# A finalize cut into three deferred stages, and a reciprocal moved from VectorE to ScalarE

## The chip, the cores and the metric

The kernel runs on all 8 cores of one Trainium2 chip. Each core takes 2 of the 16 sequences and works through them one after the other, with no exchange between cores. The metric is the device time in microseconds (us) of the slowest core. Inside a core five engines run their own in-order instruction queues and meet through semaphores: TensorE (PE, matmuls), VectorE (DVE, elementwise work), ScalarE (ACT, table functions), GpSimd (POOL) and SyncE (SP), which here only issue transfers.

## The reference, cut to what matters

One decoder layer on x of 16 x 2048 x 1024: RMSNorm, an input projection, 8 heads of block-sparse attention ("moba", head width 64, three selected key blocks of 256 and the own block), 4 heads of differential attention ("diff"), a gated merge, an output projection, then a SwiGLU FFN. The two places that the change touches are the ends of the two attentions. A moba head ends in a softmax division:

```
p = softmax(concat(lp, lo))          # masked logits, ALiBi
out = p @ v                          # per head, 64 wide
```

A diff head takes the difference of two softmaxes and normalises the result:

```
a  = softmax(q1 k1) - lam * softmax(q2 k2)
yb = a @ v                           # 128 wide
yb = rms_norm(yb, diff_subln_g, 1e-5) * (1 - lam_init)
```

## The kernel before, in words

Per sequence the program runs these stages in order: norm and transpose of x into `hT`; a loop over 8 attention groups, which fills `yT`; the merge with the two gates; the output projection; the FFN in two halves. Barriers of all engines stand between attention, merge and FFN.

Groups 0 to 3 of the attention loop are moba, two heads each; groups 4 to 7 are diff, one head with two maps each. In both, the queries are cut into 4 chunks of 512 (c = 0 to 3), and chunk c runs over its 4c + 4 causal key tiles of 128. One key tile (for diff, one key tile of one map) is an item. `attention` issues for item i: the score matmul of item i + 1 (`qk`, L536, with the causal mask added by L540 on the diagonal), the exponential of item i on ACT (L550, into one of four `pbf` buffers), and then the probability-times-value matmuls of item i on PE (L556; called PV below). There are two score banks in PSUM, so `qk` is never more than one item ahead. A moba head has 40 items with one PV matmul each; its V carries columns of ones, so the softmax sums fall out in the other 64 rows of the same bank (3 or 4 in turn). A diff head has 80 items, the two maps in turn, with two PV matmuls each: values into bank 3 or 4, and ones, giving the sums, into bank 5 or 6.

After the last key tile of a chunk `finalize` is called, between the PV of that item and the `qk` of the next but one. For moba it takes the reciprocal of the sums on DVE (L579) and multiplies (L601 or L606) into `yT`. For diff it is one chain: Ln and Exp on ACT (L575, L576) give the reciprocal of the first sums, DVE multiplies (L631); the same for the second map (L634); DVE subtracts (L636), ACT squares (L639), PE sums the squares with a matmul of ones (L641), DVE adds the epsilon (L643), ACT takes Ln and Exp (L645, L646), DVE multiplies into `yT` (L648). All of it shares one set of scratch buffers and one dependency record, `dfb`, and it is issued in one go, so every ACT instruction of it stands in ACT's queue ahead of the exponential of the next item.

The projections of the next group are the filler: `prep_units` is a generator, and `attention` takes one unit from it after every third item of a moba head and every sixth of a diff head. A group's first unit only loads weights; eight units then hold 8 matmuls each (L435, L446), four hold 32 small ones (L461), and for a moba group ten short units follow that compute the block gate (L487, L490 on DVE, L497 on PE, L503 on DVE, L509 on PE, L515 on DVE). Thus the gate of the next group always runs beside the second head of a moba group. Each unit's PSUM result is copied out by DVE; `pbank` gives the units two banks, 2 and 7, in turn. After the attention of a group what is left of the generator is run out.

Every operation is issued through `S.op` or `S.group`, which add a wait for the last writer of each buffer read, and for the last writer and all readers of each buffer written. Two operations that write parts of what one record stands for are ordered by it.

Of the kernel before, what the change touches and what calls it, by code (L numbers as in the profile page):

```python
# [219 lines left out]
def build(nseq=2, debug=False):  # L220
# [138 lines left out]
    for seq in range(nseq):  # L359
# [26 lines left out]
        dT1 = ar.alloc("dT1", [128, 512], F32)  # L386
        dT2 = ar.alloc("dT2", [128, 512], F32)
        dY = ar.alloc("dY", [128, 512], F32)
        dSQ = ar.alloc("dSQ", [128, 512], BF16)
        dRS = ar.alloc("dRS", [128, 512], F32)  # L390
# [28 lines left out]

        pbk = {"i": 0}  # L420

        def pbank():
# [100 lines left out]
        def attention(items, finalize, filler, every):
            n = len(items)
# [41 lines left out]
            for i in range(n):  # L566
                if i + 1 < n:
                    qk(i + 1)
                ex_pv(i)
                if filler is not None and i % every == every - 1:  # L570
                    next(filler, None)

        def recip(out_ap, in_ap, scr_ap, reads, wb_, on_act=False):
            if on_act:
                S.op("act", lambda e: e.activation(out=scr_ap, in_=in_ap, func=AF.Ln), reads=reads, writes=[wb_])  # L575
                S.op("act", lambda e: e.activation(out=out_ap, in_=scr_ap, func=AF.Exp, scale=-1.0),  # L576
                     reads=[wb_], writes=[wb_])
            else:
                S.op("dve", lambda e: e.reciprocal(out=out_ap, in_=in_ap), reads=reads, writes=[wb_])  # L579

        def run_moba(g, filler):
            sl = g % 2
            for hx in range(2):
                items = []
                for c in range(4):
                    nk = 4 * c + 4
                    bank = 3 + ((hx * 4 + c) % 2)
                    lap_of = (lambda kt: VV[sl][:, kt, 0:128]) if hx == 0 else (lambda kt: VV[sl][:, kt, 64:192])
                    for kt in range(nk):
# [4 lines left out]
                def fin(it, hx=hx):
                    bank, c = it["bank"], it["c"]
                    cs = slice(c * 512, (c + 1) * 512)
                    rb, rbb = rbuf[c % 2], rbufb[c % 2]
                    rs_ = rscr[c % 2]
                    if hx == 0:
                        recip(rb[0:64, :], ps[64:128, bank, :], rs_[0:64, :], [PB[bank]], rbb)  # L600
                        S.op("dve", lambda e: e.tensor_tensor(out=yT[0:64, g, cs], in0=ps[0:64, bank, :],  # L601
                                                              in1=rb[0:64, :], op=ALU.mult),
                             reads=[PB[bank], rbb], writes=[yTb])
                    else:
                        recip(rb[64:128, :], ps[0:64, bank, :], rs_[64:128, :], [PB[bank]], rbb)
# [4 lines left out]

        def run_diff(g, filler):
# [13 lines left out]
            def fin(it):  # L625
                if it["mp"] == 0:
                    return
                c = it["c"]
# [7 lines left out]
                S.op("dve", lambda e: e.scalar_tensor_tensor(out=dY[:], in0=dT2[:], scalar=neglam[:, 0:1], in1=dT1[:],  # L636
                                                             op0=ALU.mult, op1=ALU.add),
                     reads=[dfb, cb], writes=[dfb])
                S.op("act", lambda e: e.activation(out=dSQ[:], in_=dY[:], func=AF.Square), reads=[dfb], writes=[dfb])  # L639
                bank = pbank()  # L640
                S.group("pe", [lambda e: e.matmul(ps[:, bank, :], lhsT=ones_bf[:], rhs=dSQ[:], start=True, stop=True)],  # L641
                        reads=[dfb, cb], writes=[PB[bank]])
                S.op("dve", lambda e: e.tensor_scalar(out=dRS[:], in0=ps[:, bank, :], scalar1=1.0 / 128, scalar2=1e-5,  # L643
                                                      op0=ALU.mult, op1=ALU.add), reads=[PB[bank]], writes=[dfb])
                S.op("act", lambda e: e.activation(out=dRS[:], in_=dRS[:], func=AF.Ln), reads=[dfb], writes=[dfb])  # L645
                S.op("act", lambda e: e.activation(out=dRS[:], in_=dRS[:], func=AF.Exp, scale=-0.5),  # L646
                     reads=[dfb], writes=[dfb])
# [202 lines left out]
```

How the kernel before makes its waits and increments, by code:

```python
    def _wait(self, E, deps):  # L57
        for key, n in deps.items():
            if key == ("c", "pe") and E.name == "pe":
                continue
            if E.seen.get(key, 0) >= n:
                continue
            E.eng.wait_ge(self.semof[key], n)
            E.seen[key] = n
# [28 lines left out]
    def op(self, engname, fn, reads=(), writes=()):  # L93
        E = self.E[engname]
        self._wait(E, self._deps(reads, writes))
        ins = fn(E.eng)
        E.cnt += 1
        ins.then_inc(E.sem, 1)
        ev = (("c", engname), E.cnt)
        self._mark(ev, reads, writes)
        return ev
# [1 line left out]
    def group(self, engname, fns, reads=(), writes=()):  # L103
        E = self.E[engname]
        self._wait(E, self._deps(reads, writes))
        ins = None
        for fn in fns:
            ins = fn(E.eng)
        E.cnt += 1
        ins.then_inc(E.sem, 1)
        ev = (("c", engname), E.cnt)
        self._mark(ev, reads, writes)
        return ev
# [1 line left out]
    def dma(self, q, out, in_, reads=(), writes=()):  # L115
        E = self.E[q]
        i = self.dnext[q]
        self.dnext[q] = (i + 1) % len(self.dsem[q])
        slot = self.dsem[q][i]
        key = ("d", q, i)
        deps = self._deps(reads, writes)
        if slot[1] > 0 and deps.get(key, 0) < slot[1]:
            deps[key] = slot[1]
        self._wait(E, deps)
        E.eng.dma_start(out=out, in_=in_).then_inc(slot[0], 16)
        slot[1] += 16
        ev = (key, slot[1])
        self._mark(ev, reads, writes)
        return ev
```

## Time and profile before

| what | value |
|---|---|
| median of 2 runs | 3920.19 us (3916.91 to 3923.46) |
| the profiled execution | 3920.34 us, span of its slowest core 3919.2 us |
| busy, share of the span | PE 71%, DVE 33%, ACT 32%, PE weight loads 31%, POOL 5% |
| the two moba stages | 195.5 to 575 us and 2150 to 2530 us |
| the two diff stages | 575 to 1076 us and 2530 to 2999 us |

A timeline row gives the start in us, the duration in us, the engine, the line, the operation and its tiles; "x2" means two of a kind in a row merged into one row, and the bracket at its end is the idle time of the engine just before, with the instruction that ended it. The end of a matmul is modelled: 0.38 us is shown for a 512-column matmul in the stretches where the granted clock is 1.00 and 0.63 us where it is 0.50, while the next one starts earlier than that. The granted clock of 1.00 is 2.4 GHz, 0.50 is 1.2 GHz.

### The profile page before, as it was taken

What the parts mean: (1) busy time and instruction counts of PE and PEld (TensorE: products, weight loads), DVE (VectorE), ACT (ScalarE), POOL (GpSimd) and SP (SyncE); (2) the same over time, 40 slices, a digit from 0 to 9 for tenths busy, and PEclk for the clock granted to TensorE, in tenths of its full rate; (3) what the DMA queues carried; (4) which work ended last, traced back from release to release, by engine and by line L of the source; (5) the groups of instructions that cost most, each with busy time, mean ns of one, the idle gap of its engine ahead of it and who ended that gap; (6) DMA issues with size and microseconds to landing.
All of it is one profiled execution on the core that took longest, in us unless ns stands there. A gap on an engine that the chain in (4) does not pass through costs nothing.

```text
span 3919.2 us, 43297 instructions; the slowest of 8 cores (3901.7 to 3919.2 us)
## 1 busy us (share of the span) xinstructions
PE 2781.1 (71%) x13664; PEld 1224.6 (31%) x13664; DVE 1305.3 (33%) x1849; ACT 1269.8 (32%) x2526; POOL 189.6 (5%) x230
## 2 busy tenths in 40 slices
PE   0388887676499439949914777777665984599598
PEld 0233333233144114424412333332332431244244
DVE  3456652222033411222244666522211343112212
ACT  2244444444422221121122444444453222211211
POOL 0000000000010011001000000000000100110010
PEclk9877778788799869979956777898877997799799
DMA  3200010000142576326132000000002436562361
GB/s 72 52 9 11 12 14 1 11 4 1 21 56 33 165 130 76 65 66 78 46 87 46 11 11 12 12 6 6 3 1 35 50 68 183 86 74 61 70 76 44
DMA packets 227052, 182.32 MB, mean 47 GB/s; under 512 B 106384, under 2 KB 196624, under 8 KB 226832
## 3 DMA queue, kind: packets, MB, share of 16 engines
q0 software_dynamic: 199712, 87.05, 18.7%
q1 hardware_dynamic: 27120, 92.50, 7.3%
q8 instruction: 118, 1.93, 0.2%
q14 instruction: 102, 0.84, 0.1%
HBM read 233.00 MB, written 33.55 MB: 68 GB/s over the span
## 4 chain that ended last, share of the span: by engine, by line
PE 55%; DMA 13%; ACT 11%; DVE 11%; issue 9%; ACTq 0%; DVEq 0%; SPq 0%; POOL 0%; POOLq 0%
PE ps L556 9%; PE ps L815 8%; PE ps L797 7%; PE ps L800 7%; ACT pbf L550 6%; PE ps L536 5%; PE ps L435 4%; DMA xin<-x 3%; PE ps L461 3%; PE ps L446 3%; DMA Wd<-w_down 3%; PE ps L712 2%; PE ps L715 2%; DMA wgu<-w_gate 2%; DVE rbuf L579 2%
## 5 line engine op out<-in xcount | busy, mean ns | idle before, releaser
L550 ACT ACTIVATE pbf<-ps 128x512 bf16<-128x512 f32 (+3 forms) x1280 | 665.0, 533 | 850.4 <-PE ps L536 433.8
L556 PE MATMUL ps<-pbf,vv 128*128 128x512 bf16 (+3 forms) x1280 | 519.5, 406 | 201.1 <-ACT pbf L550 171.5
L536 PE MATMUL ps<-qk,qk 80*128 80x512 bf16 (+3 forms) x1280 | 527.3, 415 | 0.0
L332 PE MATMUL ps<-ident,hn 128*128 128x128 bf16 x512 | 64.7, 306 | 468.8 <-DVE ss L324 405.2
L797 PE MATMUL ps<-h2T,wgu 128*128 128x512 bf16 x1408 | 344.0, 389 | 50.3 <-DMA wgu<-w_up 45.2
L800 PE MATMUL ps<-h2T,wgu 128*128 128x512 bf16 x1408 | 336.8, 382 | 0.0
L556 PEld LDWEIGHTS ps<-pbf,vv 128*128 128x128 bf16 x1280 | 130.0, 102 | 587.0 <-issue 564.9
L806 DVE TENSOR_TENSOR actT<-ps,sg 128x512 bf16<-128x512 f32 x176 | 121.8, 692 | 562.3 <-PE ps L800 546.2
L815 PE MATMUL ps<-Wd,actT 128*128 128x512 bf16 x1408 | 304.5, 379 | 5.1 <-DVE ss L342 5.1
L804 ACT ACTIVATE sg<-ps 128x512 f32<-128x512 f32 x176 | 105.2, 598 | 541.9 <-PE ps L797 541.8
L579 DVE RECIPROCAL rbuf<-ps 64x512 f32<-64x512 f32 x64 | 214.7, 3354 | 95.6 <-PE ps L556 94.9
L556 PE MATMUL ps<-pbf,ones 128*128 128x512 bf16 (+3 forms) x640 | 241.9, 378 | 0.0
L797 PEld LDWEIGHTS ps<-h2T,wgu 128*128 128x128 bf16 x1408 | 139.1, 99 | 224.9 <-issue 67.5
L332 PEld LDWEIGHTS ps<-ident,hn 128*128 128x128 bf16 x512 | 49.5, 137 | 484.9 <-issue 484.9
L344 ACT ACTIVATE junk<-ps 128x512 bf16<-128x512 f32 x128 | 76.5, 597 | 359.2 <-DVE ss L342 190.1
L800 PEld LDWEIGHTS ps<-h2T,wgu 128*128 128x128 bf16 x1408 | 139.3, 99 | 171.1 <-issue 9.1
L815 PEld LDWEIGHTS ps<-Wd,actT 128*128 128x128 bf16 x1408 | 137.5, 98 | 172.1 <-issue 6.9
L739 PE MATMUL ps<-woT,mT 128*128 128x512 bf16 x512 | 131.8, 417 | 62.2 <-DVE tst L351 55.7
L536 PEld LDWEIGHTS ps<-qk,qk 80*128 80x128 bf16 x1280 | 134.7, 105 | 122.5 <-issue 54.9
L435 PE MATMUL ps<-hT,wsl 128*128 128x512 bf16 x512 | 153.4, 453 | 2.5 <-ACT hT L335 2.5
L641 PE MATMUL ps<-dSQ,ones 128*128 128x512 bf16 x32 | 18.7, 585 | 180.0 <-ACT dSQ L639 180.0
L722 DVE TENSOR_TENSOR ta<-ps,sa 128x512 f32<-128x512 f32 x64 | 44.3, 692 | 254.2 <-ACT sb L720 224.0
(91 smaller groups left out, 2932.1 us busy)
## 6 DMA issues: line engine op xcount, KB each, us to landing
xin<-x SPq DMA_DIRECT2D x64, 512.0 KB, 4.1
wgu<-w_gate POOLq DMA_DIRECT2D x44, 512.0 KB, 5.8
wgu<-w_up POOLq DMA_DIRECT2D x44, 512.0 KB, 6.0
x1s<-tst SPq DMA_DIRECT2D x32, 512.0 KB, 2.9
X<-x1s SPq DMA_DIRECT2D x32, 512.0 KB, 9.4
y<-tst SPq DMA_DIRECT2D x32, 512.0 KB, 2.6
wsl<-w_in POOLq DMA_DIRECT2D x48, 256.0 KB, 4.4
Wd<-w_down POOLq DMA_DIRECT2D x22, 512.0 KB, 5.3
```

The costliest lines, as they stand in the source:

```text
L435: S.group("pe", [(lambda e, kc=kc: e.matmul(ps[:, bank, :], lhsT=w[:, kc, 0:128], rhs=hT[:, kc, cs], start=(kc == 0), stop=(kc == 7))) for ...
L446: S.group("pe", [(lambda e, kc=kc: e.matmul(ps[:, bank, :], lhsT=w[:, kc, 128:256], rhs=hT[:, kc, cs], start=(kc == 0), stop=(kc == 7))) f ...
L461: fns.append(lambda e, i=i, tt=tt, kc=kc: e.matmul(ps[:, bank, i * 128:(i + 1) * 128], lhsT=hT[:, kc, tt * 128:(tt + 1) * 128], rhs=w[:, k ...
L536: fns = [lambda e: e.matmul(ps[:, sbank, col0:512], lhsT=it["k"][0:80, kt * 128:(kt + 1) * 128], rhs=it["q"][0:80, c * 512 + col0:(c + 1) ...
L550: S.op("act", lambda e: e.activation(out=PBF[pi][:, col0:512], in_=ps[:, sbank, col0:512], func=AF.Exp), reads=[PB[sbank]], writes=[PBFb[pi]])
L556: fns.append(lambda e, bank=bank, lap=lap: e.matmul(ps[:, bank, col0:512], lhsT=lap, rhs=PBF[pi][:, col0:512], start=(it["kt"] == 0), stop ...
L579: S.op("dve", lambda e: e.reciprocal(out=out_ap, in_=in_ap), reads=reads, writes=[wb_])
L739: S.group("pe", [(lambda e, kc=kc: e.matmul(ps[:, banks[hf], :], lhsT=mT[:, kc, ts_], rhs=woT[:, kc, hf * 512:(hf + 1) * 512], start=(kc = ...
L797: S.group("pe", [(lambda e, kc=kc: e.matmul(ps[:, b0, :], lhsT=wg[:, kc, fi * 128:(fi + 1) * 128], rhs=h2T[:, kc, cs], start=(kc == 0), st ...
L800: S.group("pe", [(lambda e, kc=kc: e.matmul(ps[:, b0 + 1, :], lhsT=wg[:, kc, 256 + fi * 128:256 + (fi + 1) * 128], rhs=h2T[:, kc, cs], sta ...
L806: S.op("dve", lambda e: e.tensor_tensor(out=actT[:, f, cs], in0=ps[:, b0 + 1, :], in1=SG[k2][:], op=ALU.mult), reads=[PB[b0 + 1], SGb[k2]] ...
L815: S.group("pe", [(lambda e, f=f: e.matmul(ps[:, banks[hf], :], lhsT=actT[:, f, t8 * 128:(t8 + 1) * 128], rhs=Wd[:, f, hf * 512:(hf + 1) * ...
```

## The change

Three things change. The reciprocal of moba becomes Ln and Exp on ACT. The chain of diff becomes a first part, issued at the chunk's end, that takes the two Ln and copies the two value banks out of PSUM, and two stages put on a list `pending`: `stage_b` is issued two items later, `stage_c` two items after that (`run_pending` is called after each item, ahead of the filler). The scratch buffers are doubled, with one record `fb` for each set. At the end of a group, after the filler, what is pending is issued at once. Third, the filler units of the moba groups rotate over four banks, 2, 7, 5 and 6.

```diff
-        dR = ar.alloc("dR", [128, 512], F32)
...
-        dfb = Buf("dfin")
+        dL1 = [ar.alloc("dL1", [128, 512], F32) for _ in range(2)]
...
+        dfb = [Buf("dfin") for _ in range(2)]
...
         def pbank():
             pbk["i"] += 1
-            return (2, 7)[pbk["i"] % 2]
+            st = pbk["set"]
+            return st[pbk["i"] % len(st)]
...
+        def run_pending(flush=False):
+            while True:
+                ready = None
+                for ent in pending:
+                    if flush or ent[0] <= 0:
+                        ready = ent
+                        break
+                if ready is None:
+                    break
+                pending.remove(ready)
+                ready[1]()
+            for ent in pending:
+                ent[0] -= 1
...
                 ex_pv(i)
+                run_pending()
                 if filler is not None and i % every == every - 1:
                     next(filler, None)
...
-                        recip(rb[0:64, :], ps[64:128, bank, :], rs_[0:64, :], [PB[bank]], rbb)
+                        recip(rb[0:64, :], ps[64:128, bank, :], rs_[0:64, :], [PB[bank]], rbb, on_act=True)
...
+                S.op("act", lambda e: e.activation(out=L1[:], in_=ps[:, 5, :], func=AF.Ln), reads=[PB[5]], writes=[fb])
+                S.op("dve", lambda e: e.tensor_copy(out=O1[:], in_=ps[:, 3, :]), reads=[PB[3]], writes=[fb])
+                S.op("act", lambda e: e.activation(out=L2[:], in_=ps[:, 6, :], func=AF.Ln), reads=[PB[6]], writes=[fb])
+                S.op("dve", lambda e: e.tensor_copy(out=O2[:], in_=ps[:, 4, :]), reads=[PB[4]], writes=[fb])
+
+                def stage_b():
+                    S.op("act", lambda e: e.activation(out=L1[:], in_=L1[:], func=AF.Exp, scale=-1.0),
+                         reads=[fb], writes=[fb])
+                    S.op("act", lambda e: e.activation(out=L2[:], in_=L2[:], func=AF.Exp, scale=-1.0),
+                         reads=[fb], writes=[fb])
+                    S.op("dve", lambda e: e.tensor_tensor(out=O1[:], in0=O1[:], in1=L1[:], op=ALU.mult),
+                         reads=[fb], writes=[fb])
+                    S.op("dve", lambda e: e.tensor_tensor(out=O2[:], in0=O2[:], in1=L2[:], op=ALU.mult),
+                         reads=[fb], writes=[fb])
+                    S.op("dve", lambda e: e.scalar_tensor_tensor(out=O1[:], in0=O2[:], scalar=neglam[:, 0:1],
+                                                                 in1=O1[:], op0=ALU.mult, op1=ALU.add),
+                         reads=[fb, cb], writes=[fb])
+                    S.op("act", lambda e: e.activation(out=SQ[:], in_=O1[:], func=AF.Square), reads=[fb], writes=[fb])
+                    defer(2, stage_c)
+
+                def stage_c():
+                    bank = pbank()
+                    S.group("pe", [lambda e: e.matmul(ps[:, bank, :], lhsT=ones_bf[:], rhs=SQ[:], start=True,
+                                                      stop=True)], reads=[fb, cb], writes=[PB[bank]])
...
+                    S.op("act", lambda e: e.activation(out=RS[:], in_=RS[:], func=AF.Ln), reads=[fb], writes=[fb])
+                    S.op("act", lambda e: e.activation(out=RS[:], in_=RS[:], func=AF.Exp, scale=-0.5),
+                         reads=[fb], writes=[fb])
...
+                defer(2, stage_b)
...
+            run_pending(flush=True)
```

The lines of `attention` move from L536, L550 and L556 to L557, L571 and L577.

ACT at the end of the first chunk of the first diff head, before (L550 is the exponential of an item, L575 and L576 are Ln and Exp of the sums, L639 the square, L645 and L646 Ln and Exp of the norm):

```order
L550 ACTIVATE pbf_105<-ps 128x128
L550 ACTIVATE pbf_106<-ps 128x128
L575 ACTIVATE dRS_122<-ps 128x512
L576 ACTIVATE dR_117<-dRS_122 128x512
L575 ACTIVATE dRS_122<-ps 128x512
L576 ACTIVATE dR_117<-dRS_122 128x512
L639 ACTIVATE dSQ_121<-dY_120 128x512
L645 ACTIVATE dRS_122<-dRS_122 128x512
L646 ACTIVATE dRS_122<-dRS_122 128x512
L550 ACTIVATE pbf_103<-ps 128x512
```

The same place in the change (L571 is the exponential of an item, L655 and L657 are the two Ln, L661 to L672 `stage_b`, L682 and L683 `stage_c`):

```order
L571 ACTIVATE pbf_106<-ps 128x128
L655 ACTIVATE dL_50_117<-ps 128x512
L657 ACTIVATE dL_52_119<-ps 128x512
L571 ACTIVATE pbf_103<-ps 128x512
L571 ACTIVATE pbf_104<-ps 128x512
L661 ACTIVATE dL_50_117<-dL_50_117 128x512
L663 ACTIVATE dL_52_119<-dL_52_119 128x512
L672 ACTIVATE dSQ_125<-dO_54_121 128x512
L571 ACTIVATE pbf_105<-ps 128x512
L571 ACTIVATE pbf_106<-ps 128x512
L682 ACTIVATE dRS_127<-dRS_127 128x512
L683 ACTIVATE dRS_127<-dRS_127 128x512
```

Seven instructions in a row became 2, 3 and 2, with two exponentials of items between them; their number is the same.

ACT at the end of the first chunk of the first moba head, before and then in the change (L597 and L598 are the Ln and Exp of `recip`):

```order
L550 ACTIVATE pbf_105<-ps 128x256
L550 ACTIVATE pbf_106<-ps 128x128
L550 ACTIVATE pbf_103<-ps 128x512
L550 ACTIVATE pbf_104<-ps 128x512
L550 ACTIVATE pbf_105<-ps 128x512
```

```order
L571 ACTIVATE pbf_105<-ps 128x256
L571 ACTIVATE pbf_106<-ps 128x128
L597 ACTIVATE rscr_113<-ps 64x512
L598 ACTIVATE rbuf_115<-rscr_113 64x512
L571 ACTIVATE pbf_103<-ps 128x512
```

Two instructions that read the bank of the chunk just ended now stand ahead of the next chunk's first exponential; DVE loses L579 at the same place and keeps the multiplication.

PE at the end of the first chunk of the first diff head, before and then in the change (L641 and L677 are the matmul of ones on the squares, L438 a filler unit):

```order
L556 MATMUL ps<-pbf_106,vv_99 128x128
L556 MATMUL ps<-pbf_106,ones_45 128x128
L641 MATMUL ps<-dSQ_121,ones_45 128x512
L536 MATMUL ps<-qk_92,qk_94 128x512
L556 MATMUL ps<-pbf_103,vv_99 128x512
```

```order
L577 MATMUL ps<-pbf_106,vv_99 128x512
L577 MATMUL ps<-pbf_106,ones_45 128x512
L677 MATMUL ps<-dSQ_125,ones_45 128x512
L438 MATMUL ps<-hT_88,wsl_102 128x512 x8
L557 MATMUL ps<-qk_92,qk_94 128x512
```

The matmul of ones moved from directly behind the chunk's last PV (128 columns) to behind the PV of the fourth item after it (512 columns), where at this chunk the filler unit follows.

## Rows read from the trace of the kernel before

**Rows 1.** Stretches, sequence 1: engine busy us (instructions), granted clock, DMA share, GB/s.
```profile
195.50:575.00 379.50, 310.60 (x1551) 124.86 (x1551) 226.86 (x246) 162.46 (x316) 10.48 (x12) 0.74 0.10 11
575.00:1076.00 501.00, 323.64 (x1691) 138.89 (x1689) 102.51 (x142) 237.26 (x436) 6.62 (x8) 0.81 0.05 8
```

**Rows 2.** Waits, moba of sequence 1: waiter, releaser, us in total, times, longest.
```profile
PE ps L509 <- DVE ind L503: 12.6, 7, 2.1
...
PE ps L497 <- DVE diffw L490: 10.8, 5, 3.4
...
PE ps L556 <- DVE yT L601: 7.9, 4, 2.0
...
PE ps L497 <- DVE qk L515: 5.8, 3, 1.9
```

**Rows 3.** Timeline, end of a moba chunk without a filler, clock 0.50.
```profile
552.00 0.31 PE L556 MATMUL ps<-pbf,vv 128*128 128x128 bf16 x1
...
552.36 1.13 ACT L550 ACTIVATE pbf<-ps 128x512 bf16<-128x512 f32 x2 [0.67 <-PE ps L556]
552.42 3.35 DVE L579 RECIPROCAL rbuf<-ps 64x512 f32<-64x512 f32 x1 [2.48 <-PE ps L556]
```

**Rows 4.** Timeline, end of a moba chunk with a filler unit, clock 1.00.
```profile
209.45 1.89 PE L435 MATMUL ps<-hT,wsl 128*128 128x512 bf16 x8
209.70 0.60 ACT L550 ACTIVATE pbf<-ps 128x512 bf16<-128x512 f32 x1 [0.61 <-PE ps L556]
```

**Rows 5.** Timeline, a gate matmul and items of a moba second head.
```profile
253.94 0.60 PE L497 MATMUL ps<-qk,diffw 64*64 64x512 bf16 x1 [3.39 <-DVE diffw L490]
...
269.49 0.60 ACT L550 ACTIVATE pbf<-ps 128x512 bf16<-128x512 f32 x1 [0.26 <-PE ps L536]
...
270.54 0.60 ACT L550 ACTIVATE pbf<-ps 128x512 bf16<-128x512 f32 x1 [0.46 <-PE ps L536]
```

**Rows 6.** Timeline, end of the first chunk of the first diff head.
```profile
586.99 0.59 ACT L575 ACTIVATE dRS<-ps 128x512 f32<-128x512 f32 x1
...
587.67 0.63 ACT L576 ACTIVATE dR<-dRS 128x512 f32<-128x512 f32 x1
588.41 0.69 DVE L631 TENSOR_TENSOR dT<-ps,dR 128x512 f32<-128x512 f32 x1 [6.42 <-ACT dR L576]
...
591.41 0.75 DVE L636 SCALAR_TENSOR_TENSOR dY<-dT,neglam,dT 128x512 f32<-128x512 f32 x1
592.25 0.63 ACT L639 ACTIVATE dSQ<-dY 128x512 bf16<-128x512 f32 x1 [1.74 <-DVE dY L636]
...
593.03 0.59 PE L641 MATMUL ps<-dSQ,ones 128*128 128x512 bf16 x1 [5.52 <-ACT dSQ L639]
...
593.79 0.69 DVE L643 TENSOR_SCALAR dRS<-ps 128x512 f32<-128x512 f32 x1 [1.63 <-PE ps L641]
...
595.84 1.07 ACT L550 ACTIVATE pbf<-ps 128x512 bf16<-128x512 f32 x2
```

**Rows 7.** Groups by line: us busy, mean ns, then idle before and its releasers.
```profile
L727 DVE TENSOR_TENSOR mT<-ta,tb 128x512 bf16<-128x512 f32 x64 | 44.3, 693 | 6.6
...
L472 DVE CAST vv<-ps 128x512 bf16<-128x512 f32 x32 | 22.1, 692 | 163.7 <-PE ps L461 124.9 <-PE ps L540 33.5 <-PE ps L556 5.3
```

**Rows 8.** Timeline, diff items after that chunk end: low clock, then high.
```profile
599.48 0.60 ACT L550 ACTIVATE pbf<-ps 128x512 bf16<-128x512 f32 x1 [0.68 <-PE ps L536]
...
605.99 1.31 ACT L550 ACTIVATE pbf<-ps 128x512 bf16<-128x512 f32 x2 [0.45 <-PE ps L536]
```

**Rows 9.** Stretches behind that chunk end, columns as in rows 1.
```profile
593.03:603.50 10.47, 7.84 (x20) 2.51 (x21) 1.44 (x2) 4.03 (x7) 0.00 (x0) 0.54 0.00 0
603.50:613.98 10.48, 9.18 (x52) 4.19 (x50) 2.75 (x4) 5.14 (x12) 0.00 (x0) 1.00 0.00 0
```

**Rows 10.** Timeline, end of the second chunk of that head, with a filler unit.
```profile
620.51 3.24 PE L435 MATMUL ps<-hT,wsl 128*128 128x512 bf16 x8
...
622.93 0.58 ACT L550 ACTIVATE pbf<-ps 128x512 bf16<-128x512 f32 x1
...
623.59 0.38 PE L536 MATMUL ps<-qk,qk 80*128 80x512 bf16 x1
```

More of the change, by code:

```diff
@@ L384, in build @@
         rbufb = [Buf("rbuf") for _ in range(2)]
-        dR = ar.alloc("dR", [128, 512], F32)
[L386 to L390, printed above, removed]
-        dfb = Buf("dfin")
+        dL1 = [ar.alloc("dL1", [128, 512], F32) for _ in range(2)]
+        dL2 = [ar.alloc("dL2", [128, 512], F32) for _ in range(2)]
+        dO1 = [ar.alloc("dO1", [128, 512], F32) for _ in range(2)]
+        dO2 = [ar.alloc("dO2", [128, 512], F32) for _ in range(2)]
+        dSQ = [ar.alloc("dSQ", [128, 512], BF16) for _ in range(2)]
+        dRS = [ar.alloc("dRS", [128, 512], F32) for _ in range(2)]
+        dfb = [Buf("dfin") for _ in range(2)]
         S.dma("sp", gpre[:], g_pre.partition_broadcast(128), writes=[gpreb])
@@ L420, in build @@
         pbk = {"i": 0}
+        pbk["set"] = (2, 7, 5, 6)
         def pbank():
             pbk["i"] += 1
-            return (2, 7)[pbk["i"] % 2]
+            st = pbk["set"]
+            return st[pbk["i"] % len(st)]
         def prep_units(g):
@@ L604, in fin @@
                     else:
[L605 removed]
+                        recip(rb[64:128, :], ps[0:64, bank, :], rs_[64:128, :], [PB[bank]], rbb, on_act=True)
                         S.op("dve", lambda e: e.tensor_tensor(out=yT[64:128, g, cs], in0=ps[64:128, bank, :],
@@ L636, in fin @@
[L636 to L647, printed above, removed]
@@ L648, in fin @@
-                S.op("dve", lambda e: e.scalar_tensor_tensor(out=yT[:, 4 + j, cs], in0=dY[:], scalar=gsub[:, 0:1],
-                                                             in1=dRS[:], op0=ALU.mult, op1=ALU.mult),
-                     reads=[dfb, cb], writes=[yTb])
+                k2 = c % 2
+                L1, L2, O1, O2, SQ, RS, fb = dL1[k2], dL2[k2], dO1[k2], dO2[k2], dSQ[k2], dRS[k2], dfb[k2]
+                S.op("act", lambda e: e.activation(out=L1[:], in_=ps[:, 5, :], func=AF.Ln), reads=[PB[5]], writes=[fb])
@@ new lines, in stage_c @@
+                def stage_c():
+                    bank = pbank()
+                    S.group("pe", [lambda e: e.matmul(ps[:, bank, :], lhsT=ones_bf[:], rhs=SQ[:], start=True,
+                                                      stop=True)], reads=[fb, cb], writes=[PB[bank]])
+                    S.op("dve", lambda e: e.tensor_scalar(out=RS[:], in0=ps[:, bank, :], scalar1=1.0 / 128,
+                                                          scalar2=1e-5, op0=ALU.mult, op1=ALU.add),
+                         reads=[PB[bank]], writes=[fb])
+                    S.op("act", lambda e: e.activation(out=RS[:], in_=RS[:], func=AF.Ln), reads=[fb], writes=[fb])
+                    S.op("act", lambda e: e.activation(out=RS[:], in_=RS[:], func=AF.Exp, scale=-0.5),
+                         reads=[fb], writes=[fb])
+                    S.op("dve", lambda e: e.scalar_tensor_tensor(out=yT[:, 4 + j, cs], in0=O1[:], scalar=gsub[:, 0:1],
+                                                                 in1=RS[:], op0=ALU.mult, op1=ALU.mult),
+                         reads=[fb, cb], writes=[yTb])
@@ L657, in build @@
             if g < 4:
+                pbk["set"] = (2, 7, 5, 6)
                 run_moba(g, filler)
             else:
+                pbk["set"] = (2, 7)
                 run_diff(g, filler)
```

10 lines of the change are left out of this document (4 added, 6 removed).

## The prediction

> **What bounds the kernel now.** I read the stages first. In both attention stages no engine is full [rows 1]: PE works 311 of 380 us in moba and 324 of 501 in diff, ACT 162 and 237. The kernel goes at the pace of a loop between PE and ACT: the exponential of an item waits for its scores, PV waits for the exponential, and with two score banks `qk` is only one item ahead. Whatever ACT does between two exponentials is therefore paid by PE as well, less the time that ACT would have waited anyway. The reader should see that time in the diff items: 0.45 us per two items where the clock is high, with 1.31 us of exponentials, so 0.88 us per item; where it is low PE's three matmuls (0.43 us each) set 0.68 + 0.60 = 1.28 us per item [rows 8].
>
> Next the chunk's end in diff [rows 6]. From the first Ln (586.99) to the next exponential (595.84) ACT gives the loop nothing for 8.85 us, and PE waits 5.5 us and then again. Then the granted clock: it is 0.54 from 593.03 on for 10.5 us, then 1.00 [rows 9]. Where a dense filler unit of 8 matmuls stands in the gap, matmuls are back at 0.38 us 3 us after it began [rows 10].
>
> In moba I read the waits: PE waits for DVE 12.6 + 10.8 + 7.9 + 5.8 = 37.1 us in sequence 1 [rows 2], 74 in both sequences, which run the same program. That is where a reciprocal of 3.35 us on DVE [rows 3] can hurt: it delays the gate's chain, and the bank that the second head's fifth item needs.
>
> **The change, moba.** Removed: 64 reciprocals on DVE, and with them most of those 74 us. Not all: the gate matmul that waited 3.39 us [rows 5] has a DVE chain behind it that starts earlier by 3.35 less the 1.31 us that ACT takes (below), so about 1.35 us stays, in each of the 6 groups that have a next gate: 8 us. Gain 66; bounds 74 (all) and 37 (half of the waits are the gate's own chain).
>
> Added: 64 Ln and 64 Exp of 64x512 on ACT. The nearest rows are Ln 0.59 and Exp 0.63 on 128 partitions [rows 6]; with a gap of 0.09 between dependent ones (586.99 + 0.59 to 587.67) that is 1.31 us. Ln can start when the reciprocal did, 552.42, so the next exponential starts at 553.73 in place of 552.36 [rows 3]: 1.37 us late, and PV with it. At a chunk end that a filler unit of 8 matmuls follows, PE is busy with it until 209.45 + 1.89 = 211.34 [rows 4]; the exponential would end at 209.72 + 1.31 + 0.60 = 211.6, so only about 0.3 us shows. A head's chunks end at items 3, 11, 23 and 39, units follow items 2, 5, 8 and so on, so items 11 and 23 are covered; but in a second head the units are the gate's single matmuls and cover nothing. That makes 2 covered ends of 8 in each of 8 groups: 48 x 1.3 + 16 x 0.3 = 67 us. I take 1.3, the row of the place itself; bounds 1.37, and 0.64 if all of the 0.67 us that ACT waits there anyway [rows 3] is given back: 36 to 71 us. The multiplications stay. The four banks for the units cost and gain nothing: no wait for a bank is among the longer ones [rows 2].
>
> Moba: +67 - 66 = **+1 us**, between -38 and +34.
>
> Of this move the Trainium skill says, in "ScalarE: Activation LUTs", section "What it computes", that a reciprocal belongs on VectorE; its ground is the accuracy of ScalarE's own reciprocal function, which isn't used here. By that rule moba would stay as it is and the sum would be that of diff alone, which is 1 us less.
>
> **The change, diff.** The chain has the same ACT instructions, and ACT's queue is in order: each of the three pieces blocks it as long as the piece's chain lasts. Durations from [rows 6], for the SBUF multiplications and the PSUM copies from [rows 7] (0.69 each), a gap of 0.1 at each handover:
> - first piece: Ln 0.59, copy 0.69, Ln 0.60, two gaps: 2.1 us. The second Ln writes the same record `fb` as the copy, so it does wait for it.
> - `stage_b`: Exp, Exp, multiply, multiply, subtract, square: 0.63 + 0.63 + 0.69 + 0.69 + 0.75 + 0.63, five gaps: 4.5 us, all of it ahead of the third exponential.
> - `stage_c`: two PV matmuls, then ones to DVE's start, 0.76 us at low clock (593.03 to 593.79), DVE 0.69, Ln 0.63, Exp 0.63 and the gaps: 4.6 us, with the queued `qk`, if the clock is low, 3.3 if high (matmuls 0.22 apart, 1.89 / 8 [rows 4]).
>
> Sum 9.9 to 11.2 us, against 8.85 in one piece: the two copies out of PSUM are new steps (one hidden), and `stage_c` now waits behind PV matmuls of 512 columns. Given back: the second and third piece each begin where ACT would have waited 0.45 us. Net **+0.15 (clock high) to +1.45 us (low)** per chunk end. The cut removes no time from ACT's queue; it only moves two items into the gap.
>
> What the clock does comes on top. Before, from 596.9 (595.84 + 1.07) to 603.5 [rows 6, 9] about 5.1 items run at 1.28 in place of 0.88: 2.1 us. Afterwards PE has gaps of about 2, 4.4 and 2.8 us with two items between. I expect the clock low from the second gap until some us after the third, so the same loss again.
> - 6 ends without filler (last group, chunks 0 to 2, two sequences): between -1.95 and +1.45; I take +1.0, as a gap of 4.4 us is nearer to the 5.5 us at which it fell. +6.
> - 6 first-chunk ends of groups 4 to 6: the unit that stood after the fourth item now runs inside `stage_c`'s wait and costs nothing: -2.6, between its 1.89 and 3.24 [rows 4, 10], and the +1.0: -1.6 each. -10.
> - 12 ends of chunks 1 and 2 of these groups: the unit ran in the gap before as well and raised the clock [rows 10]. Now it runs in the first piece, and the later gaps have nothing dense behind them: a low stretch of up to 2.1 us that was not there. +0.15 to +3.55; I take +2.0. +24.
> - 8 group ends: everything is flushed in a row, and the Exp waits for the second copy: 2.1 + 0.8 + 4.5 + matmul, DVE, Ln, Exp 3.1 = 10.5 against 8.85. +13.
>
> Diff: +6 - 10 + 24 + 13 = **+33 us**, between -22 (the clock never falls: -12, -23, 0, +13) and +62.
>
> Sum +34 on the profiled execution's 3920.3 us (its span is 3919.2; the median of the runs, 3920.2, is the same): **3954 us**. Two per cent are 78 us, about what a measurement of this kernel can tell from no change.
>
> **The rivals.**
> 1. *The clock stays high in diff*, because no gap is as long as 5.5 us. For it: in [rows 9] only such a gap precedes the fall. Against: PE is also thinly used between the gaps. Diff then is -22 and the time 3899. The Trainium skill, "TensorE: Matmul & The Clock Gate", section "HAM oscillation — how this bites in real kernels", has this rule: bursts that follow each other closely keep the full clock, long waits between them start every burst cold. By that rule cutting the gap pays; no trace here shows gaps of 2 to 4 us at a diff chunk end.
> 2. *The second moba heads keep the high clock*, since DVE no longer stalls PE at the change of heads. Their items take (0.26 + 0.60 + 0.46 + 0.60) / 2 = 0.96 us [rows 5]; at high clock I estimate 0.78 (two diff items less one matmul of 0.21 each pair: (1.76 - 0.21) / 2). 320 items x 0.18 = -58: 3896. Against: ACT's two blocks at that place leave PE about as empty. Both together: about 3841, just over 2% faster.
> 3. *Slower: the blocks lower the clock in the first moba heads too.* The place is the chunk ends there at items 3, 11 and 23; the price 320 x 0.18 = 58 us for items and, if the units run low as well, up to 1.35 us (3.24 - 1.89) for each of about 100, 130 more; I take 100: 4054. It decides if the units after items 5 and 8 no longer raise the clock, as an end that is not covered stands just ahead. For it: the granted mean of 0.74 [rows 1] shows that moba lives near the edge. Against: the unit itself is dense.
> 4. *The cut does not give what it says at all*: no 0.45 is given back and the clock stays low throughout, (11.2 - 8.85) = 2.35 x 24 + 13 + 1 = +70: 3990.
>
> **How the numbers follow.** Forecast 0.53; rival 1 alone 0.13, rival 2 alone 0.07, both 0.06; rival 3 0.11; rival 4 0.10. The range 3870 to 4005 holds the forecast with its bounds, rivals 1, 2 and 4 alone, and leaves out both gains together, rival 3, and tails of the bounds: 0.2. Faster by over 2% (under 3842): about half of "both" and tails, 0.07. Slower by over 2% (over 3998): rival 3 and some of rival 4, 0.14. Within: 0.79.
>
> **What would show it.** In the profile after: no reciprocal on DVE, DVE's busy time down by about 64 x 3.35 - 64 x 0.69 = 170 us and ACT's up by about 64 x 1.22 = 78; PE's waits for the gate's DVE lines in moba down to some 4 us a sequence; first exponential of a chunk in moba 1.3 us later behind its PV; in diff three gaps of about 2, 4.4 and 3 us in place of one of 9, and the Square's ACT row with some 2.4 us of idle before it on DVE. The granted clock of the diff stages (0.81 before) near 0.8 speaks for the forecast, over 0.9 for rival 1; moba's second heads at 1.00 for rival 2, first heads at 0.50 for rival 3. I am wrong if the exponentials start inside the blocks that I counted, or if PE waits elsewhere.

## The result, and the profile after

The changed kernel takes 3944.29 us (median of 11 runs), the one before 3924.09 us (10 runs, taken with it). The ratio is 1.0052, 95% interval 1.0041 to 1.0064: 20 us slower, within 2%. Ratios below leave out runs that a disturbed die slowed, which the medians and ranges don't; times of experiments are therefore given as their ratio to the kernel before times 3924.

The stages first. The next two views are the four attention stretches of the kernel before (core 7) and after (core 3): sequence 1 moba, then diff, sequence 2 moba, then diff, each from the first `qk` or the first diff PV on; columns as in [rows 1]. The attention of diff ends before the 1076 us taken there: its stretch is 470 us, not 501.

```profile
195.83:579.39 383.56, 313.39 (x1567) 126.03 (x1566) 228.41 (x247) 165.29 (x322) 10.48 (x12) 0.74 0.10 12
579.39:1049.15 469.76, 320.52 (x1676) 137.71 (x1674) 100.21 (x141) 234.42 (x430) 2.62 (x3) 0.82 0.02 4
2148.40:2527.63 379.23, 305.24 (x1566) 124.87 (x1566) 228.32 (x247) 164.28 (x322) 10.49 (x12) 0.77 0.10 12
2527.63:2995.80 468.17, 319.40 (x1676) 137.81 (x1674) 100.38 (x142) 234.22 (x431) 2.62 (x3) 0.83 0.03 4
```

```profile
197.59:581.03 383.44, 315.11 (x1567) 125.40 (x1567) 124.69 (x216) 202.91 (x386) 10.49 (x12) 0.76 0.10 12
581.03:1062.61 481.58, 339.50 (x1676) 142.58 (x1674) 119.20 (x171) 227.70 (x430) 2.62 (x3) 0.78 0.02 3
2155.74:2539.13 383.39, 313.67 (x1566) 125.03 (x1566) 125.10 (x216) 203.03 (x386) 10.49 (x12) 0.77 0.10 12
2539.13:3015.30 476.17, 330.17 (x1676) 140.62 (x1674) 119.14 (x172) 227.22 (x431) 2.62 (x3) 0.80 0.02 3
```

Moba went by -0.1 and +4.2 us, although DVE lost 104 us of work in each; diff by +11.8 and +8.0, with a lower granted clock (0.78 and 0.80 for 0.82 and 0.83). Together +24, which is the result to within a few microseconds. These are single cores, though. From the first `qk` to the first Ln the moba stretches of the eight cores spread over up to 7 us in the kernel before (386.7 to 393.6 in sequence 2), so a change of 4 us there can't be told from none.

The end of the first diff chunk answers to [rows 6]; this is its timeline in the changed kernel.

```profile
587.09 0.59 ACT L655 ACTIVATE dL<-ps 128x512 f32<-128x512 f32 x1
...
587.78 0.69 DVE L656 COPY dO<-ps 128x512 f32<-128x512 f32 x1 [7.14 <-ACT dL L655]
588.57 0.60 ACT L657 ACTIVATE dL<-ps 128x512 f32<-128x512 f32 x1 [0.89 <-DVE dO L656]
589.06 1.08 ACT L571 ACTIVATE pbf<-ps 128x512 bf16<-128x512 f32 x2
...
589.90 0.38 PE L577 MATMUL ps<-pbf,vv 128*128 128x512 bf16 x1 [2.08 <-ACT pbf L571]
...
590.16 0.63 ACT L661 ACTIVATE dL<-dL 128x512 f32<-128x512 f32 x1
590.48 0.63 PE L557 MATMUL ps<-qk,qk 80*128 80x512 bf16 x1
...
594.06 0.63 ACT L672 ACTIVATE dSQ<-dO 128x512 bf16<-128x512 f32 x1 [2.54 <-DVE dO L669]
594.59 1.07 ACT L571 ACTIVATE pbf<-ps 128x512 bf16<-128x512 f32 x2
595.32 0.59 PE L577 MATMUL ps<-pbf,vv 128*128 128x512 bf16 x1 [2.93 <-ACT pbf L571]
...
597.40 0.63 PE L677 MATMUL ps<-dSQ,ones 128*128 128x512 bf16 x1
597.83 3.17 PE L438 MATMUL ps<-hT,wsl 128*128 128x512 bf16 x8
...
599.00 0.63 ACT L682 ACTIVATE dRS<-dRS 128x512 f32<-128x512 f32 x1 [3.34 <-DVE dRS L679]
...
600.25 0.58 ACT L571 ACTIVATE pbf<-ps 128x512 bf16<-128x512 f32 x1
...
600.84 0.38 PE L557 MATMUL ps<-qk,qk 80*128 80x512 bf16 x1
```

The three blocks are there: exponentials come in pairs at 589.06 and 594.59 and next at 600.25. The blocks last 2.0 us (587.09 to 589.06), 4.4 (590.16 to 594.59) and 4.6 (595.66, the end of the pair, to 600.25): 11.0 us against 8.85 before. ACT idles 0.89, 2.54 and 3.34 us inside them, always for DVE or for PE through DVE. The place is typical: over the 24 chunk ends that are not a group's end the blocks, taken from the end of ACT's instruction before to the next exponential, have means of 1.88, 4.33 and 4.55 us, at a mean granted clock of 0.98, 0.72 and 0.53.

The clock is down at 590.48 (0.63 us shown for a matmul). At this chunk end it had been down before as well and was up only for a short while:

```profile
580.00:586.70 6.70, 6.01 (x26) 3.22 (x27) 0.64 (x1) 2.91 (x7) 0.00 (x0) 0.50 0.00 0
586.80:590.10 3.30, 1.04 (x7) 0.32 (x6) 1.38 (x2) 2.30 (x5) 0.00 (x0) 1.00 0.00 0
```

A clearer case is the second chunk end of the last group, where no filler unit stands and the clock was up before. The first view has two stretches, columns as in [rows 1], the second the three longest waits of PE at that end:

```profile
979.30:986.10 6.80, 4.29 (x30) 2.09 (x28) 1.01 (x2) 4.18 (x11) 0.00 (x0) 1.00 0.00 0
986.20:1003.10 16.90, 11.59 (x27) 3.54 (x28) 3.85 (x6) 7.54 (x14) 0.00 (x0) 0.50 0.00 0
```

```profile
986.42 0.58 PE L577 MATMUL ps<-pbf,vv 128*128 128x512 bf16 x1 [2.08 <-ACT pbf L571]
...
991.72 0.59 PE L577 MATMUL ps<-pbf,vv 128*128 128x512 bf16 x1 [2.58 <-ACT pbf L571]
...
997.38 0.58 PE L577 MATMUL ps<-pbf,vv 128*128 128x512 bf16 x1 [2.52 <-ACT pbf L571]
```

No wait there is longer than 2.58 us, and still the clock stays at 0.50 from the first of them until behind the third.

Moba by its waits in sequence 1, columns as in [rows 2]: PE's wait for exponentials before, then the rows of after.

```profile
PE ps L556 <- ACT pbf L550: 30.2, 69, 0.7
```

```profile
PE ps L577 <- ACT pbf L571: 45.0, 75, 1.9
...
PE ps L577 <- DVE diffw L493: 5.9, 3, 2.1
PE ps L577 <- DVE yT L628: 5.9, 3, 2.1
PE ps L577 <- DVE yT L623: 5.3, 5, 1.9
...
PE ps L512 <- DVE ind L506: 1.3, 1, 1.3
PE ps L500 <- DVE diffw L493: 1.3, 3, 0.6
```

The gate's own waits (L512, L500, the lines L509 and L497 of before) are down to 2.6 us. The waits of PV that stand under DVE are to be read with care: the timeline of one chunk end shows what they are.

```profile
551.66 0.59 ACT L597 ACTIVATE rscr<-ps 64x512 f32<-64x512 f32 x1 [0.78 <-PE ps L577]
552.34 0.63 ACT L598 ACTIVATE rbuf<-rscr 64x512 f32<-64x512 f32 x1
552.99 1.08 ACT L571 ACTIVATE pbf<-ps 128x512 bf16<-128x512 f32 x2
553.14 0.69 DVE L628 TENSOR_TENSOR yT<-ps,rbuf 64x512 bf16<-64x512 f32 x1 [7.99 <-ACT rbuf L598]
553.84 0.58 PE L577 MATMUL ps<-pbf,vv 128*128 128x512 bf16 x1 [1.90 <-DVE yT L628]
```

The first exponential of the pair ends at 553.59 and PV starts 0.25 us later, as in the kernel before at the same place (552.96 to 553.21), where it waited for the exponential alone; the multiplication ends at 553.83 by chance. In all 11 of these PV waits the exponential had ended 0.25 us before PV began, while DVE's end lies anywhere from 0.13 us before to just behind it. So these 17.1 us are ACT's block too. The block itself is 1.33 us (551.66 to 552.99).

Cost and gain can also be seen apart. These are the first and the second moba head, each from its first exponential to the end of its last, before and then after, columns as in [rows 1]:

```profile
196.64:242.45 45.81, 40.19 (x262) 20.25 (x261) 25.31 (x26) 19.99 (x40) 0.00 (x0) 0.93 0.00 1
244.41:294.06 49.65, 36.17 (x101) 9.32 (x99) 32.15 (x43) 21.02 (x40) 2.62 (x3) 0.55 0.17 16
```

```profile
198.39:246.97 48.58, 41.29 (x262) 20.18 (x261) 15.40 (x23) 23.68 (x46) 0.00 (x0) 0.90 0.00 1
250.00:292.62 42.62, 35.67 (x99) 9.26 (x99) 18.50 (x38) 24.33 (x46) 1.75 (x2) 0.57 0.19 19
```

The first head, which has no gate beside it, became 2.8 us longer; the second, which has one, 7.0 us shorter. All eight first heads lost 1.7 to 3.6 us, all six second heads with a gate gained 6.3 to 7.1, and the two without one lost 1.6 and 5.2. The pauses between heads, where a head's last chunk ends, grew by about 1.1 us each.

### The profile page after: what moved, and what is told of

It is laid out like the page before. It is cut to its first block, busy times and chain, and to the rows that moved or that the text cites. A ratio compares the mean times of both kernels' runs of the same rounds, so it can differ in the third digit from the quotient of the medians.

```text
span 3939.7 us, 43343 instructions; the slowest of 8 cores (3915.4 to 3939.7 us)
## 1 busy us (share of the span) xinstructions
PE 2815.2 (71%) x13664; PEld 1231.9 (31%) x13664; DVE 1136.1 (29%) x1849; ACT 1331.6 (34%) x2654; POOL 189.6 (5%) x230
## 4 chain that ended last, share of the span: by engine, by line
PE 55%; ACT 13%; DMA 12%; issue 10%; DVE 9%; ACTq 1%; DVEq 0%; SPq 0%; POOL 0%; POOLq 0%
PE ps L577 10%; PE ps L856 8%; PE ps L838 7%; PE ps L841 7%; ACT pbf L571 6%; PE ps L557 5%; PE ps L449 3%; DMA xin<-x 3%; DMA Wd<-w_down 3%; PE ps L464 3%; PE ps L753 2%; PE ps L756 2%; DMA wgu<-w_gate 2%; PE ps L438 2%; ACT junk L325 1%
## 5 line engine op out<-in xcount | busy, mean ns | idle before, releaser
L571 ACT ACTIVATE pbf<-ps 128x512 bf16<-128x512 f32 (+3 forms) x1280 | 657.2, 532 | 685.6 <-PE ps L557 342.9
L577 PE MATMUL ps<-pbf,vv 128*128 128x512 bf16 (+3 forms) x1280 | 534.3, 418 | 361.0 <-ACT pbf L571 316.2
L557 PE MATMUL ps<-qk,qk 80*128 80x512 bf16 (+3 forms) x1280 | 539.5, 425 | 0.0
L577 PEld LDWEIGHTS ps<-pbf,vv 128*128 128x128 bf16 x1280 | 132.3, 103 | 757.9 <-issue 739.9
L577 PE MATMUL ps<-pbf,ones 128*128 128x512 bf16 (+3 forms) x640 | 257.7, 403 | 0.0
L557 PEld LDWEIGHTS ps<-qk,qk 80*128 80x128 bf16 x1280 | 137.4, 107 | 131.5 <-issue 73.6
L438 PE MATMUL ps<-hT,wsl 128*128 128x512 bf16 x512 | 140.2, 423 | 2.5 <-ACT hT L335 2.5
L449 PE MATMUL ps<-hT,wsl 128*128 128x512 bf16 x512 | 136.5, 415 | 0.0
L561 PE MATMUL ps<-negtri,ident 128*128 128x128 bf16 x512 | 125.6, 245 | 0.0
L464 PE MATMUL ps<-wsl,hT 128*128 128x128 bf16 x2048 | 123.7, 219 | 0.0
```

What stands on the lines that cost most here:

```text
L438: S.group("pe", [(lambda e, kc=kc: e.matmul(ps[:, bank, :], lhsT=w[:, kc, 0:128], rhs=hT[:, kc, cs], start=(kc == 0), stop=(kc == 7))) for ...
L449: S.group("pe", [(lambda e, kc=kc: e.matmul(ps[:, bank, :], lhsT=w[:, kc, 128:256], rhs=hT[:, kc, cs], start=(kc == 0), stop=(kc == 7))) f ...
L464: fns.append(lambda e, i=i, tt=tt, kc=kc: e.matmul(ps[:, bank, i * 128:(i + 1) * 128], lhsT=hT[:, kc, tt * 128:(tt + 1) * 128], rhs=w[:, k ...
L557: fns = [lambda e: e.matmul(ps[:, sbank, col0:512], lhsT=it["k"][0:80, kt * 128:(kt + 1) * 128], rhs=it["q"][0:80, c * 512 + col0:(c + 1) ...
L561: fns.append(lambda e: e.matmul(ps[:, sbank, col0:col0 + 128], lhsT=ident[:], rhs=negtri[:], start=False, stop=True))
L571: S.op("act", lambda e: e.activation(out=PBF[pi][:, col0:512], in_=ps[:, sbank, col0:512], func=AF.Exp), reads=[PB[sbank]], writes=[PBFb[pi]])
```

## The experiments

The theory: ACT's in-order queue is the path at every chunk end, so what counts is how long the inserted instructions hold it, waits included; cutting the chain into three holds it no shorter; and the clock that falls in the gaps adds to that. The rivals: the loss is moba's, or the clock's alone, or that of PE's own work.

**One half of the change alone.** The kernel before with `on_act=True` in both `recip` calls of moba:

```diff
-recip(rb[0:64, :], ps[64:128, bank, :], rs_[0:64, :], [PB[bank]], rbb)
+recip(rb[0:64, :], ps[64:128, bank, :], rs_[0:64, :], [PB[bank]], rbb, on_act=True)
```

> The kernel before with only the moba reciprocal moved to Ln and Exp on ACT. Theory (each block of ACT at a chunk end is paid, the waits for DVE are got back): gain and cost cancel, +0 to +10 us against before; in the two profiles the moba stages came out +0.2 and +4 to +7 us. Rival (the DVE waits were the larger part and the diff cut alone costs the 20 us): -20 us or better.

Measured: 0.9992 (0.9963 to 1.002), which is -3 us, between -15 and +8. Cost and gain cancel as far as this interval tells.

**The other half**, the change without `on_act=True` in moba:

> The change with the moba reciprocal left on DVE. Theory (the three pieces of the diff chain block ACT as long together as the one did, and the clock falls in them): +15 to +25 us against before, by the profiles of before and after, whose diff stages differ by +12 and +8. Rival (cutting the chain is neutral, the ACT reciprocal costs the 20 us): within 5 us of before.

Measured: 1.0046 (1.0031 to 1.0061), +18 us. The loss is diff's.

**The four banks undone,** here and in the line that sets them ahead of each moba group:

```diff
-pbk["set"] = (2, 7, 5, 6)
+pbk["set"] = (2, 7)
```

> The change with the filler units of moba on banks 2 and 7 alone, as before. Theory (no unit waits for a bank once the reciprocal is off DVE): the same as the change within 3 us. Rival (the four banks are what keeps the change from costing more): +10 us or more against the change.

Measured: 1.006 (1.0047 to 1.0073), as the change within the intervals. No effect of the banks is seen.

**ACT's wait shortened.**

```diff
 def stage_b():
 ...
-    S.op("act", ... func=AF.Square), reads=[fb], writes=[fb])
     defer(2, stage_c)
 def stage_c():
+    S.op("act", ... func=AF.Square), reads=[fb], writes=[fb])
     bank = pbank()
```

> The change with one instruction moved: the Square goes from the end of stage_b to the head of stage_c, two items later, so that ACT does not wait at it for three DVE operations. Theory (ACT's wait in its in-order queue is the price): the second piece falls from 4.5 to 1.4 us and the third grows by 0.7, -2.4 us for each of 24 chunk ends, -58 us against the change, some 3885. Rival (the clock, low from the first gap on, sets the pace, so a shorter gap gives little): within 15 us of the change.

Measured: 0.9894 (0.9874 to 0.9913), so 0.9843 of the change: -62 us for one instruction issued two items later, -58 expected. The diff stretches of this kernel:

```profile
582.73:1031.13 448.40, 319.96 (x1647) 139.66 (x1674) 119.14 (x171) 228.68 (x430) 2.62 (x3) 0.84 0.03 4
...
2503.38:2949.10 445.72, 319.32 (x1647) 138.93 (x1674) 119.21 (x172) 228.63 (x431) 2.62 (x3) 0.84 0.03 4
```

ACT's busy time is that of the change (228.7 for 227.7), the stretch is 33 us shorter: what went is waiting. By the 24 chunk ends, the second block fell from 4.33 to 1.22 us and the third stayed at 4.55, where 0.7 more was expected. But the granted clock rose as well, to 0.84 from 0.78 and 0.80, so this run doesn't part the wait in the queue from what the wait does to the clock.

**The clock held up.** Useless matmuls in the gaps:

```diff
+def warm(k):
+    wbank = pbank()
+    S.group("pe", [... e.matmul(ps[:, wbank, :], lhsT=ones_bf[:], rhs=hT[:, kc, 0:512], ...) for kc in range(k)],
+            reads=[hTb, cb], writes=[PB[wbank]])
 def stage_b():
 ...
+    warm(8)
     defer(2, stage_c)
 def stage_c():
 ...        # matmul of ones
+    warm(6)
```

> The change with useless dense matmuls of 512 columns added on PE, 8 behind stage_b and 6 behind the matmul of ones in stage_c, into a filler bank that nothing reads. If ACT's queue alone sets the time: nothing gained, 0 to +30 us where they run past the end of the gap. If the low clock after the gaps is a good part of the cost (2.1 us and the 1.3 us of stage_c at each of 18 chunk ends): down by up to 60 us, with the granted clock of the diff stages over 0.9.

Measured: 0.9904 (0.9883 to 0.9925), -58 us against the change, with PE doing more work. The diff stretches:

```profile
582.23:1036.31 454.08, 360.21 (x1900) 157.99 (x1898) 119.40 (x171) 228.60 (x430) 2.62 (x3) 0.91 0.03 4
...
2516.45:2970.90 454.45, 354.32 (x1900) 155.67 (x1898) 119.41 (x172) 228.42 (x431) 2.62 (x3) 0.93 0.03 4
```

The granted clock is 0.91 and 0.93. The first two blocks of ACT are as long as in the change (means 1.88 and 4.35 us), the third, in which PE's matmuls stand, is 3.77 for 4.55. By the medians of the eight cores 54 us of the gain fall on the 18 chunk ends that have no filler unit in `stage_c`, 3.0 us each. So "ACT's queue alone" falls, the low clock counts too; and PE's own work, of which there is more here, was not the bound.

**ACT hardly waiting.** The chain in pieces of one ACT instruction, with a dependency record for each buffer; in outline, not word for word:

```diff
+S.op("act", ... Ln of ps[:, 5, :] into L1, writes=[l1b])   # then DVE copies banks 3 and 4 to O1, O2
+def p1(): ...  # ACT Ln L2
+def p2(): ...  # ACT Exp L1; DVE O1 *= L1
+def p3(): ...  # ACT Exp L2; DVE O2 *= L2, O1 += neglam * O2
+def p5(): ...  # ACT Square
+def p6(): ...  # PE ones; DVE scale and eps
+def p7(): ...  # ACT Ln
+def p8(): ...  # ACT Exp; DVE into yT
+for k, fn in ((1, p1), (2, p2), (3, p3), (5, p5), (6, p6), (7, p7), (8, p8)):
+    defer(k, fn)
```

> The change with the diff chain cut so that ACT never waits in it: one ACT instruction of the chain per item (Ln, Ln, Exp, Exp, Square, Ln, Exp behind items 0, 1, 2, 3, 5, 7, 8), DVE's operations beside the items, one dependency record per buffer; flushed at a group's end as in the change. Theory (what counts is how long the chain holds ACT's queue): 7 x 0.63 = 4.4 us of ACT per chunk end less some 1.5 us of idle it falls into, against 8.8 to 11, so -6 to -8 us at 24 ends, -140 to -190 us against the change, 3755 to 3805. Rival (PE or the clock is the bound in diff and the gaps only expose it): -50 us or less.

Measured: 0.9495 (0.9474 to 0.9516), -198 us against before and -219 against the change. The same chunk end:

```profile
586.83 0.60 ACT L571 ACTIVATE pbf<-ps 128x512 bf16<-128x512 f32 x1
...
587.31 0.62 ACT L661 ACTIVATE dL<-ps 128x512 f32<-128x512 f32 x1
587.78 0.63 ACT L571 ACTIVATE pbf<-ps 128x512 bf16<-128x512 f32 x1
...
588.44 0.63 ACT L665 ACTIVATE dL<-dL 128x512 f32<-128x512 f32 x1
...
588.98 0.58 ACT L571 ACTIVATE pbf<-ps 128x512 bf16<-128x512 f32 x1
...
591.81 0.63 ACT L680 ACTIVATE dSQ<-dO 128x512 bf16<-128x512 f32 x1 [0.61 <-DVE dO L675]
...
595.83 0.63 ACT L691 ACTIVATE dRS<-dRS 128x512 f32<-128x512 f32 x1 [1.20 <-DVE dRS L686]
```

Every exponential now has at most one instruction of the chain before it. ACT still waits in the chain, 0.61 and 1.20 us here, but over all 32 chunk ends 75 us where it waited 210 in the change. The diff stretches are 371.57 and 371.27 us at a clock of 0.95. By the ratios this kernel is 160 us under the run with useless matmuls, whose clock is nearly as high: of what a chunk end costs, the larger part is ACT's queue and not the clock. The run beat its range by some 30 us; I had priced ACT's time alone, and the clock, 58 us by the run before, would cover that, which is argued and not shown. Shorter pieces and separate records came together, so their shares aren't known.

**Moba deferred.** Ln one item after the chunk's end, Exp and the multiplication two after:

```diff
-recip(..., on_act=True); S.op("dve", ... into yT)
+def m1(): ...  # ACT Ln
+def m2(): ...  # ACT Exp; DVE multiply into yT
+defer(1, m1)
+defer(2, m2)
```

> The change with the moba Ln issued one item after the chunk's end and the Exp two items after, so that Ln does not wait for the last PV and each stands where ACT has 0.26 to 0.46 us of idle. Theory: the block falls from 1.37 us to 1.22 less 0.7 = 0.5 us at 48 ends, -40 us against the change. Rival (the waits for DVE, whose multiplication now comes two items later, take it back): within 10 us of the change.

Measured: 1.0022 (0.9985 to 1.0058), 12 us under the change with intervals that overlap: unclear, and not the 40 expected.

**All of it**, and the flush at a group's end kept only after groups 3 and 7:

```diff
-            run_pending(flush=True)
+            if g in (3, 7):
+                run_pending(flush=True)
```

> Thin pieces in diff and deferred moba reciprocal together, and the pieces of a diff group's last chunk carried into the next group instead of flushed (flush only after the last moba and the last diff group). Theory: the two gains add, and 6 group ends give 7 us more each: -220 to -270 us against the change, 3675 to 3725. Rival (they share the same PE limit): no better than the thin pieces alone.

Measured: 0.9398 (0.9378 to 0.9419), 3688 us, -257 against the change. Its moba stretches are 374.28 and 376.86 us, 16 less than in the change for both sequences, its diff stretches 359.95 and 360.18, 23 less than the thin pieces alone. By the stretches the deferred reciprocal gives 16 of the 40 us that I expected of it.

**The reciprocal back on DVE in that kernel** (`recip` as before, thin pieces and carry kept):

> The same thin pieces with carry, but the moba reciprocal on DVE as in the kernel before. Theory (the deferred reciprocal on ACT gains some 8 us per sequence in moba by the profiles, 374 to 377 us against 383 and 379): +5 to +20 us against the 3690 us. Rival (where the reciprocal is does not matter once it is out of the way): within 5 us.

Measured: 0.9481 (0.941 to 0.9552), a wide interval; its moba stretches take 383.92 and 384.74 us, 18 more than the 751 of the kernel above. Those 18 are in the expected span, but the whole profiled execution is 34 us longer (3717.6 for 3683.5), of which the diff stretches hold 6; that is above the span. The intervals of the two ratios overlap, so by how much the reciprocal on DVE is slower in this kernel isn't settled.

**The low clock of the second moba heads priced.** The same kernel with one useless matmul behind each item of a second head, and the filler units on banks 2 and 7, as bank 5 takes these matmuls:

```diff
 ex_pv(i)
+if dense:   # second head
+    S.group("pe", [lambda e: e.matmul(ps[:, 5, :], lhsT=ones_bf[:], rhs=hT[:, 0, 0:512], start=True, stop=True)],
+            reads=[hTb, cb], writes=[PB[5]])
```

> The thin pieces with carry and deferred moba reciprocal (3690 us), with one useless matmul of 512 columns behind each item of a second moba head (into bank 5; filler units back on banks 2 and 7), to price the low clock there. If the clock comes up with it and that is what those heads lose: the price of the second rival, 320 items x 0.18 = -58 us, less what the matmuls cost while the clock is still low, so -20 to -55 us, granted clock of the moba stages from 0.76 to over 0.9. If PE's own work is the bound there: 320 x 0.21 to 0.43 us longer, +65 to +135 us, clock unchanged.

Measured: 0.9371 (0.9356 to 0.9386), 3677 us, the fastest of all, but only some 11 us under the same kernel without these matmuls, and the two intervals overlap. Its first moba stretch, and that of the kernel without them:

```profile
199.49:568.04 368.55, 300.83 (x1727) 133.89 (x1726) 126.10 (x216) 201.49 (x386) 10.49 (x12) 0.95 0.11 12
```

```profile
198.65:572.93 374.28, 317.95 (x1567) 124.97 (x1567) 125.95 (x216) 201.66 (x386) 10.49 (x12) 0.76 0.10 12
```

The clock did come up, from 0.76 to 0.95, and the stretch lost 6 us, the other moba stretch 5. Both expectations missed. What is shown is that these matmuls gain little there. What the low clock costs by itself is not: the 320 matmuls are work of PE's, and at 0.22 us each, the distance of matmuls at the high clock (600.84 to 601.06), they are 70 us by estimate, of which an unknown part stands in the way of the items.

## Why the prediction was right

The time (3954 forecast, 3944 measured) and the sign were right, and so was the reason: the cut frees no time in ACT's queue. By steps, with the intervals between the first Ln of successive chunks in the two profiles (for the first, 613.98 - 586.99 = 26.99 us before and 611.23 - 587.09 = 24.14 after):

| step | chunk ends | forecast us | from the profiles us | medians of the 8 cores us |
|---|---|---|---|---|
| diff, last group | 6 | +6 | +4.5 | +5.7 |
| diff, first chunks of groups 4 to 6 | 6 | -10 | -19.0 | -18.5 |
| diff, chunks 1 and 2 of these | 12 | +24 | +24.6 | +24.1 |
| diff, group ends | 6 of the 8 | +10 | +9.9 | +9.8 |
| moba | 64 | +1 | +4.1 | +0.9 |

- **The blocks.** 2.1, 4.5 and 3.3 or 4.6 us were forecast; 2.0, 4.4 and 4.6 stand in the timeline. The run with the Square moved shows that they are paid. One sum in them is off: 1.89 / 8 is 0.24 us and not 0.22; 0.22 is right for the distance of matmuls all the same (600.84 to 601.06).
- **Partly luck.** The +1.0 and +2.0 us per end of the first and third step were choices inside ranges of 3.4 us each. The third step came out at 2.05, from 1.06 to 3.49 at the single ends.
- **The mis-sized term** is that of the first chunks, -1.6 forecast and -3.2 measured each. I took 2.6 us for the filler unit that is now hidden in `stage_c`; at the low clock it takes 3.17 (597.83). And the matmuls are fast again at 600.84, right behind it, where before the low stretch lasted to 603.5: 2.7 us less, at 0.40 us for each item of 1.28 [rows 8], is 0.8 by estimate. Together 1.4 of the 1.6 us missed.
- **The clock.** I expected it low from the second gap on. Over the 24 ends that is what the mean clock of the three blocks says (0.98, 0.72, 0.53), though single ends differ: at 986.20 it is low from the first gap on. The loss of 2.1 us per end and 1.3 in `stage_c` that I gave it was of the right size: 18 such ends would give 61 us, and matmuls that keep the clock up gave 58 back, 54 of them at these 18 ends. The first rival (the clock stays high) is refuted by 0.78 and 0.80. Its ground and mine was a gap of 5.5 us at which the clock fell, and that was read wrongly: in the kernel before the clock was 0.50 from 578.9 to 585.6 already, and 1.00 only from there to 589.1, and after the change it fell without any such gap. By the rule of the Trainium skill, "TensorE: Matmul & The Clock Gate", section "HAM oscillation — how this bites in real kernels", long idle waits between bursts of matmuls are what brings the low clock. The trace agrees in part: with the gaps filled the clock was 0.91 and 0.93, but it was 0.50 also where PE's longest wait was 2.58 us.
- **Moba.** Both terms came out near their size. Gain: the gate's waits and those for the bank, 37.1 us a sequence, came down to 2.6, so 69 for 66 forecast (the waits of PV under DVE are ACT's block, as shown). Cost: PE's waits for exponentials went from 30.2 to 45.0 us in sequence 1, and 17.1 stand under DVE: 32 a sequence, 64 for 67. That the two cancel to +1 is more than this sum of waits can tell; the run with the moba half alone gives it an interval of -15 to +8 us.
- **The second rival** did not come: the second heads stayed at the low clock (0.57 for 0.55). Its price of 58 us was not borne out: with the clock brought up by useless matmuls the kernel gained 11, from which the cost of these matmuls is not parted.
- **The third and fourth rivals** did not come: the clock of the first moba head went only from 0.93 to 0.90, and the time is 46 us under that of no slack at all (3990).

Open: why the deferred moba reciprocal gives 16 us where 40 were expected, and what the low clock of the second heads costs.

## What to carry to other kernels

Cutting a serial chain and issuing its pieces later gained nothing here as long as the pieces waited inside an in-order queue that the loop needs. It paid when each instruction was put so far behind its producer that it hardly waited: one instruction per iteration, with a dependency record for each buffer. Sum up how long each piece holds the queue, waits included, and compare that with the uncut chain. Moving work from an idle engine to the one in the loop is a trade, and the waits it removes must be counted against the block it adds.

## What was unexpected of the hardware

At a chunk end where no wait of PE was longer than 2.58 us, TensorE ran at 1.2 GHz for 16.9 us (986.20 to 1003.10), after 2.4 GHz just before. Useless matmuls made a kernel faster: 14 of them at each chunk end lifted the granted clock of diff from 0.79 to 0.92 and took 58 us off. In moba a like lift, 0.76 to 0.95, by one useless matmul for each item of the second heads, took only 6 us off a stretch of 374.
